# Gate and up products of a feed-forward by seven block products, the down product in chunks

**Profiler page.** One profiled execution on the slowest core, in us unless ns is written; L12 is line 12 of the kernel. 1 busy time (PEld: TensorE's weight loads), 2 busy tenths in 40 slices (PEclk: granted clock), 3 DMA queues, 4 the chain that ended last, 5 costly groups with the idle time before them and its releaser, 6 DMA issues. The chain is left out here.

```text
span 3174.6 us, 39298 instructions
## 1 busy us (share of the span) xinstructions
PE 3070.6 (97%) x15352; PEld 2478.9 (78%) x15352; DVE 1241.9 (39%) x1997; ACT 928.7 (29%) x1623; POOL 1391.7 (44%) x1074
## 2 busy tenths in 40 slices
PE   8999999989999999999999999999999999999998
PEld 5887777778777788887767888878888776788886
DVE  8466244746433222222375322332222237532233
ACT  4356442435453211103463211021110346421101
POOL 2443445524343545445341544454444434154542
PEclk8999999999999999999999999999999999999999
DMA  6222315213231222232110222222222221022222
GB/s 262 100 82 105 101 57 210 103 67 113 87 110 40 73 101 92 85 97 95 67 41 28 93 97 93 91 90 101 98 85 92 86 80 41 28 92 93 88 91 72
DMA packets 45861, 287.78 MB, mean 91 GB/s; under 512 B 5496, under 2 KB 6008, under 8 KB 18680
## 3 DMA queue, kind: packets, MB, share of 16 engines
q1 hardware_dynamic: 42480, 270.32, 24.2%
q10 hardware_dynamic: 3240, 15.53, 1.5%
HBM read 283.67 MB, written 2.16 MB: 90 GB/s over the span
## 5 line engine op out<-in xcount | busy, mean ns | idle before, releaser
L1926 POOL TENSOR_TENSOR w_parts<-w_raw,w_parts 128x512 fp32r<-128x512 f32 (+1 forms) x544 | 703.2, 1321 | 752.9 <-DVE w_parts L2061 702.4
L1986 PE MATMUL PS<-x_parts,w_parts 128*128 128x512 f32 x4224 | 961.1, 390 | 4.5 <-ACT x_parts L799 4.5
L1986 PEld LDWEIGHTS PS<-x_parts,w_parts 128*128 128x128 f32 x4224 | 793.4, 188 | 173.7 <-issue 5.3
L139 POOL TENSOR_TENSOR w_parts<-w_raw,w_parts 128x512 fp32r<-128x512 f32 x380 | 532.6, 1432 | 820.4 <-ACT w_parts L128 790.6
L369 PE MATMUL PS<-x_parts,w_parts 128*128 128x512 f32 x2784 | 698.6, 397 | 14.8 <-POOL w_parts L139 13.7
L369 PEld LDWEIGHTS PS<-x_parts,w_parts 128*128 128x128 f32 x2784 | 521.2, 189 | 135.5 <-POOL w_parts L139 17.8
L2027 PE MATMUL PS<-hidden_parts,w_parts 128*128 128x512 f32 x2112 | 482.9, 390 | 0.0
L2027 PEld LDWEIGHTS PS<-hidden_parts,w_parts 128*128 128x128 f32 x2112 | 396.2, 188 | 83.8 <-issue 1.9
L2068 DVE TENSOR_TENSOR ffn_buffers<-PS,ffn_buffers 128x512 f32<-128x512 f32 x88 | 60.9, 692 | 732.1 <-PE PS L1986 708.9
L128 ACT CAST w_parts<-w_raw 128x2048 fp32r<-128x2048 f32 (+1 forms) x92 | 172.1, 1870 | 140.6 <-PE PS L369 52.3
L2061 DVE CAST w_parts<-w_raw 128x2048 fp32r<-128x2048 f32 (+1 forms) x144 | 156.9, 1089 | 113.4 <-PE PS L2027 113.4
(11 more groups left out here) (396 smaller groups left out, 3116.2 us busy)
## 6 DMA issues: line engine op xcount, KB each, us to landing
w_raw<-in_w_gu SPq DMA_DIRECT2D x88, 1024.0 KB, 4.7
w_raw<-in_w_in SPq DMA_DIRECT2D x70, 1024.0 KB, 4.8
w_raw<-in_w_d SPq DMA_DIRECT2D x64, 704.0 KB, 4.0
w_raw<-in_w_out SPq DMA_DIRECT2D x24, 1024.0 KB, 4.8
m_all<-in_w_next SPq DMA_DIRECT2D x14, 1024.0 KB, 8.2
m_all<-in_w_gate SPq DMA_DIRECT2D x8, 1024.0 KB, 4.8
ssd_buffers<-decay_rows ACTq DMA_DIRECT2D x16, 512.0 KB, 3.9
m_all<-in_w_next ACTq DMA_DIRECT2D x2, 1024.0 KB, 14.1
```

What stands on the lines that cost most here:

```text
L139: last = pool.tensor_tensor(parts[:, self.slot(u), 1, at:to], raw[:, self.slot(u), at:to], parts[:, self.slot(u), 0, at:to].bitcast(F32), ...
L1926: last = pool.tensor_tensor(WP[:, b, 1, at:to], RAW[:, b, at:to], WP[:, b, 0, at:to].bitcast(F32), ALU.subtract)
L1986: return pe.matmul(PS[:, 2 * b + g, :], WP[:, slot(b), w, c:c + P], XS[:, x, k, :], start=start, stop=stop)
```

**Old kernel.**

| what | value |
|---|---|
| time, median of 3 runs | 3179.36 us (3177.45 to 3179.67) |
| span of the profiled execution | 3174.6 us |
| TensorE matmul busy | 3070.6 us (97%), 15352 matmuls |
| VectorE busy | 1241.9 us (39%) |
| ScalarE busy | 928.7 us (29%) |
| GpSimd busy | 1391.7 us (44%) |
| gate and up matmuls (L1986) | 4224, 961.1 us busy |
| down matmuls (L2027) | 2112, 482.9 us busy |
| DMA | 287.78 MB, mean 91 GB/s |

**Task.**

```python
D_MODEL, SEQ, DEPTH, D_FF = 1024, 512, 2, 2816
ALPHA = (2.0 * DEPTH) ** 0.25

def swiglu(x, wg, wu, wd):
    return (jax.nn.silu(x @ wg) * (x @ wu)) @ wd

def second_block(x, ...):
    for l in range(DEPTH):
        x = layer_norm(ALPHA * x + 0.5 * swiglu(x, ffn_wg[l, 0], ffn_wu[l, 0], ffn_wd[l, 0]), ln_g[l, 0], ln_b[l, 0])
        m = token_mix(x, w_in[l], w_out[l], ...)
        x = layer_norm(ALPHA * x + m, ln_g[l, 1], ln_b[l, 1])
        x = layer_norm(ALPHA * x + 0.5 * swiglu(x, ffn_wg[l, 1], ffn_wu[l, 1], ffn_wd[l, 1]), ln_g[l, 2], ln_b[l, 2])
    return x
```

**Change tried.** Six of the 22 hidden tiles stay as they were. The other 16 are taken in pairs: a pair's gate weights (1024 by 256) are one "quad", its up weights another. In a quad the weights are cut into two by two blocks of 512 by 128, and `X` into two by two blocks of 512 features by 256 tokens; seven block products (the form of Strassen and Winograd) stand in for the eight of the plain product. Each is 4 x 3 matmuls of 256 columns. VectorE makes the sums of weight blocks, their low parts and the combinations of results; ScalarE rounds. The combinations of `X` are made once per feed-forward.

The down product becomes five chunks of hidden tiles: four chunks of 4 tiles, whose 32 partial products of 12 matmuls are run two behind a tile or quad and added to `X`, and a last chunk of 6 tiles (8 products of 18 matmuls) at the end. The loops over units are unrolled, and the weights are laid out anew on the host to suit. In the diff below the allocation of buffers, the layout, and the old code that is removed (shown above) are left out.

```diff
-        KH = KF // 2
-        DN = KH * P
+        CONV = 6
+        PAIRS = (KF - CONV) // 2
+        QUADS = 2 * PAIRS
+        EARLY, FINAL = 4, 6
+        CHUNKS = (KF - FINAL) // EARLY
+        PARTIALS = CHUNKS * KD
+        HALF, QUARTER = T // 2, KD // 2 * P
+        SMALL = EARLY * P
+        FFN_UNITS = ([("tile", n) for n in range(CONV)] + [("quad", n) for n in range(QUADS)]
+                     + [("final", n) for n in range(KD // 2)])
+        NU = len(FFN_UNITS)
+        PRODUCTS = dict(tile=2, quad=7, final=2)
+
+        def partials_with(u):
+
+            first = 2 * (u - (CONV - 2))
+            return (first, first + 1) if 0 <= first < PARTIALS else None
...
+            def raw_free(self, u):
+
+                kind, q = FFN_UNITS[u]
+                return (self.sums, 8 + 6 * q + 5) if kind == "quad" else (self.low, self.cast_count(u))
...
+                    for u in range(2, NU):
+                        sp.wait_ge(*self.raw_free(u - 2))
+                        sp.dma_start(RAW[:, slot(u % 2), 0:self.size(u)], self.source(u)).then_inc(self.loaded[u % 2], 16)
+                        if u == 3:
+                            if half == 0:
+                                sp.wait_ge(*before.finished)
+                                sp.dma_start(par[:, 0:P2N], dr["par2"][self.l]).then_inc(self.s_par, 16)
+                        for d in partials_with(u - 1) or ():
+                            send_small(d)
...
+                    def hidden_low(n, tile):
+                        pool.wait_ge(self.hid_high, n)
+                        pool.tensor_tensor(hid(1, tile), pt[:, tile % 2, :], hid(0, tile).bitcast(F32),
+                                           ALU.subtract).then_inc(self.hid_low, 1)
+
+                    def small_low(d):
+                        pool.wait_ge(self.small_high, d + 1)
+                        pool.tensor_tensor(small_parts[:, d % 2, 1, :], small_raw[:, d % 2, :],
+                                           small_parts[:, d % 2, 0, :].bitcast(F32), ALU.subtract).then_inc(self.small_low, 1)
...
+                    def run_partial(d):
+                        c, m = divmod(d, KD)
+                        pe.wait_ge(self.small_low, d + 1)
+                        if d >= 2:
+                            pe.wait_ge(self.added, d - 1)
+                        for i in range(EARLY):
+                            k = (0, 1, 3, 2)[i] if c else i
+                            if m == 0 and i != 1:
+                                pe.wait_ge(self.hid_low, EARLY * c + max(i + 1, 2))
+                            for j, (w, x) in enumerate(passes):
+                                last = pe.matmul(PS[:, 6 + d % 2, :], small_parts[:, d % 2, w, k * P:(k + 1) * P],
+                                                 hid(x, EARLY * c + k), start=(i == j == 0), stop=(i == EARLY - 1 and j == 2))
+                        last.then_inc(self.partial, 1)
+
+                    def run_quad(u, q):
+                        b = slot(u % 2)
+                        kept_quarters = lambda i: lambda a, k: WP[:, b, a, i * QUARTER + k * P:i * QUARTER + (k + 1) * P]
+                        sum_quarters = lambda i: lambda a, k: more[:, b, a, i * QUARTER + k * P:i * QUARTER + (k + 1) * P]
+                        s1, a22, a11, a12 = (kept_quarters(i) for i in range(4))
+                        s3, s2, s4 = (sum_quarters(i) for i in range(3))
+                        part = lambda k0, t0: lambda a, k: XS[:, a, k0 + k, t0:t0 + HALF]
+                        b11, b21, b22 = part(0, 0), part(4, 0), part(4, HALF)
+                        n1, t2, n3, n4 = (lambda a, k, n=n: xt[:, a, n, k, :] for n in range(4))
+
+                        def multiply(w, x, n, first):
+                            for k in range(4):
+                                for i, (wa, xa) in enumerate(passes):
+                                    last = pe.matmul(bank(q, n), w(wa, k), x(xa, k), start=(first and k == 0 and i == 0),
+                                                     stop=(k == 3 and i == 2), skip_group_check=True)
+                            last.then_inc(self.product, 1)
+
+                        pe.wait_ge(*quad_sums(q, 5))
+                        if q < 2:
+                            pe.wait_ge(self.ready, CONV - 1 + q)
+                        else:
+                            d = (q - 2) // 2
+                            pe.wait_ge(*((self.ready, CONV + 3 * d + 1) if q % 2 else (self.activated, CONV + 3 * d + 1)))
+                        multiply(a11, b11, 0, True)
+                        pe.wait_ge(*quad_sums(q, 6))
+                        if q >= 2:
+                            pe.wait_ge(self.combined, 5 * (q - 2) + 4)
+                        multiply(s2, t2, 1, True)
+                        if q == 0:
+                            pe.wait_ge(self.ready, CONV)
+                        if q >= 2:
+                            pe.wait_ge(self.combined, 5 * (q - 2) + 5)
+                        multiply(s1, n1, 2, True)
+                        pe.wait_ge(self.combined, 5 * q + 1)
+                        multiply(s3, n3, 1, False)
+                        pe.wait_ge(self.copied, q + 1)
+                        multiply(a12, b21, 0, False)
+                        pe.wait_ge(self.combined, 5 * q + 2)
+                        multiply(a22, n4, 1, False)
+                        pe.wait_ge(self.combined, 5 * q + 3)
+                        multiply(s4, b22, 2, False)
+
+                    def run_final(u, n):
+                        b, kt = slot(u % 2), FINAL
+                        pe.wait_ge(self.low, self.cast_count(u))
+                        for e in range(2):
+                            m = 2 * n + e
+                            if m < 2:
+                                pe.wait_ge(self.combined, 5 * (QUADS - 1) + 4 + m)
+                            else:
+                                pe.wait_ge(self.added, PARTIALS + m - 1)
+                            for i in range(kt):
+                                k = i if i < kt - 2 else 2 * kt - 3 - i
+                                if m == 0 and i in (0, kt - 2, kt - 1):
+                                    pe.wait_ge(self.hid_low, KF - 2 + max(0, i - kt + 3))
+                                if m == KD - 1 and i == 4:
+                                    ln.first_sums(pe)
+                                for j, (w, x) in enumerate(passes):
+                                    at = (e * kt + k) * P
+                                    last = pe.matmul(PS[:, 4 + m % 2, :], WP[:, b, w, at:at + P], hid(x, KF - FINAL + k),
+                                                     start=(i == j == 0), stop=(i == kt - 1 and j == 2))
+                            last.then_inc(self.product, 1)
+                            if m == 2:
+                                ln.spread_shift(pe)
...
+                    for u in range(1, CONV):
+                        pe.wait_ge(self.low, u + 1)
+                        if u >= 2:
+                            pe.wait_ge(self.ready, u - 1)
+                        unit(u % 2)
+                        for d in partials_with(u) or ():
+                            run_partial(d)
+                    for u in range(CONV, NU):
+                        kind, n = FFN_UNITS[u]
+                        if kind == "quad":
+                            run_quad(u, n)
+                            for d in partials_with(u) or ():
+                                run_partial(d)
+                        else:
+                            run_final(u, n)
...
+                    def raw_high(u, q):
+                        b = slot(u % 2)
+                        act.wait_ge(*self.finished_with(u - 2))
+                        act.wait_ge(*quad_sums(q, 2))
+                        act.copy(WP[:, b, 0, :], RAW[:, b, :]).then_inc(self.wide, 1)
+
+                    def sums_high(u, q):
+                        act.wait_ge(*quad_sums(q, 4))
+                        act.copy(split3(more[:, slot(u % 2), 0, :], 3), sums).then_inc(self.wide, 1)
+
+                    def small_high(d):
+                        act.wait_ge(self.small_loaded[d % 2], 16 * (d // 2 + 1))
+                        if d >= 2:
+                            act.wait_ge(self.partial, d - 1)
+                        act.copy(small_parts[:, d % 2, 0, :], small_raw[:, d % 2, :]).then_inc(self.small_high, 1)
+
+                    def copy_first(q):
+                        act.wait_ge(*quad_product(q, 1))
+                        if q >= 2:
+                            act.wait_ge(self.combined, 5 * (q - 2) + 4)
+                        act.copy(firsts[:, q % 2, :], bank(q, 0)).then_inc(self.copied, 1)
...
+                        if q is not None:
+                            copy_first(q)
+                        if quad(u + 1) is not None:
+                            raw_high(u + 1, quad(u + 1))
+                            sums_high(u + 1, quad(u + 1))
```

(209 more changed lines are left out.)

129 lines of the change are left out of this document (84 added, 45 removed).

**Outcome.** Slower: a run takes 3.1% more time than it did.

The changed kernel takes 3275.0 us (median of 4 runs, 3270.5 to 3286.2) against 3179.5 us for the kernel before in the same comparison: ratio 1.0308, 95% interval 1.029 to 1.0327. It is 3% slower where 1.3% faster was forecast.

What follows compares the result with a forecast made beforehand. The prediction took TensorE to bound the kernel where the change acts: 3179 us, less 48 gained in the quads, plus 8 allowed for waits, gives 3139 us, between 3115 and 3172, with chance 0.78 of faster.

Steps and rivals of the forecast that it cites:

- What TensorE gains: In the quads: 84 matmuls of 256 columns take 10.15 us against 10.90 for 48 of 512; 48 us over 64 quads.
- VectorE within a quad: VectorE's new work per quad: at most 13.3 us at 685 ns per 512-wide operation, against 15.6 us on TensorE.
- a deadline of 4.4 us: In a quad: residual addition, four block additions (3.4 us) and one combination must finish before the third product ends; called close.
- The prediction's allowance: For the tight combination in the quads and the normalisation at the end: 2 us per feed-forward, 8 in all.
- The contrary case: In every quad VectorE's ordered chain runs late, TensorE waits 1.2 us or more: 29 us slower, 3208 us; chance of slower 0.15.
- the normalisation's vector work: At the end of each feed-forward: this work must fit into about 33 us of final products.

**Why the prediction was wrong.**

**The main cause.** Seven block products instead of eight were faster on TensorE, and two waits cost more than twice that gain. In the quads TensorE's fourth product waited for VectorE's first combination of results, because additions of weight blocks queued ahead of it were held up while GpSimd worked (1.66 us instead of 0.69); with only VectorE's order changed the kernel took 3182.4 us instead of 3275.0 (92.6 less), and with GpSimd's work beside the quads cut to 8 columns instead, so that most low parts of the down product were left out, 3186.9 (88.1 less). At the end of each feed-forward TensorE waited 8.3 us for a weight split that stood too late in GpSimd's queue; with that order alone changed, 3241.7 (33.4 less). With both orders changed it took 3144.3 us, 1.0% under the kernel before.

**What TensorE gains: right.** The prediction priced a quad's 84 matmuls of 256 columns at 10.15 us from matmuls of that width elsewhere, against 10.90 for the 48 of 512 columns, 48 us for 64 quads. Without waits a quad took 10.07 us, so (10.90 - 10.07) x 64 = 53 us. The down product's pieces cost what their matmuls cost: 24 in 5.47 us, 0.228 each.

**VectorE within a quad: the step that failed.** The prediction let VectorE's ordered work in a quad fit at 685 ns for each 512-wide operation, and GpSimd had no place in that sum. It gave 3.4 us to a residual addition and four block additions, and one combination after them, ahead of a deadline of 4.4 us, and called it close. The 685 ns came from an operation of the kernel before that never began while GpSimd was in one of its own, so it was the time beside a GpSimd idle at its start. In the change one event, the end of a piece's matmuls, starts the residual addition with the four block additions behind it, and, by way of ScalarE's rounding, GpSimd's split for a later piece. So the second addition took 1.66 us in all 64 quads, the third 1.67 in 24 of them and the fourth 1.64 in 12. In a plain quad the combination ended 4.97 us after the quad's first matmul; without the 0.97 us lost by one addition it would have been 4.0, in time. The wait was 0.56 us in 40 quads, 1.5 in 8 and 2.5 in the 12 where four GpSimd operations came in a row: 64.4 us listed in all.

The price of 1.66 us already stood in the trace of the kernel before. Another operation of the same shape with two inputs from SBUF, L1025 (shortest, median, longest in ns), took 0.69 us in the 8 starts with GpSimd idle and 1.67 in the 8 with GpSimd in an operation; the median of all 16, 1180 ns, is the time of none of them:

```profile
L1025 DVE TENSOR_TENSOR retention_buffers<-retention_buffers x16: 691/1180/1674, 57.3 to 612.0; 128x512 f32<-128x512 f32 x16
```

The listed waits understate the loss. The plain quad with 0.56 us listed took 10.88 us, 0.81 more than the 10.07 without waits, and 7 of the waits of 2.5 us were followed by a stretch at 0.50 of the clock (in one, 14 matmuls in 2.8 us, 0.2 each where 0.12 is usual). In all, the quads with their pieces took 259.8 to 262.1 us per feed-forward, and 237.9 once VectorE's order was changed. The prediction's allowance was 2 us per feed-forward for this and the end together; removing the quads' waits alone gave back 92.6 / 4 = 23 us per feed-forward, or 1.4 us per quad. The contrary case that it named, a wait of 1.2 us or more in every quad and 3208 us, had the place, the direction and nearly the price right, but it was given a chance of 0.15, and it left out the wait at the end.

The Trainium skill, "SBUF — State Buffer", section "Who interferes with whom", states that a VectorE instruction with two inputs in SBUF contends with a GpSimd instruction that reads SBUF, and that the port pair they share is "an exclusive lock". The trace agrees: the second addition lost 0.97 us of the 1.12 that GpSimd's operation still had to run at its start (medians of 64). The combination, which has one of its two inputs in PSUM, took 0.41 us whether GpSimd ran at its start (12 times) or not (52).

**The end of the quads: not seen.** The prediction asked whether the normalisation's vector work fits beside the final products. It never followed GpSimd's queue over the seam, where the first final weights, rounded 9 us before TensorE needed them, lay behind two hidden tiles that did not exist yet. That is 8.3 us in each of four feed-forwards, and with the weights' split put first the kernel was 33.4 us faster.

**The rest.** With both orders changed the gain is 33 us, not 53. In the last feed-forward of that kernel the six plain tiles and their four pieces took 78.4 us, 2.1 more than 6 x 10.90 + 10.95, and the final products 38.4 us up to the last matmul's start, some 2 more than the same matmuls and sums within the old down product (124.2 less 384 x 0.228 = 36.6). Of the 2.1, 1.5 are a wait for GpSimd's split of a plain tile's weights: four operations of it took 8.9 us while VectorE combined `X`, and 5.0 us for the tile before. Four times these 4 us is 16. From the first gate matmul to the start of the last down matmul, the four feed-forwards took 36 us less than before (1456.0 to 1419.9); what is missing from there to 33, about 3 us, lies outside them and was not traced to a line. So the allowance of 8 us was half of what the seams cost. For a kernel without the two waits 3139 would have been 5 us off, helped by a gain on TensorE that was 5 us larger than forecast.

**What to carry to other kernels.**

A duration read from a trace holds for the company that the operation had there: before moving work beside another engine, look which operations of both will run at the same time, and price a VectorE operation with two inputs from SBUF with the rest of GpSimd's running one added. Where a group of equal operations has two durations in a trace, as L1025 here, split it by what the other engine was doing. When a tight deadline hangs on one short operation in an ordered queue, put it ahead of the long ones that nobody waits for yet; here that was worth 92.6 us, and it left the contention in place. Follow every ordered queue over each seam between stages, also that of the engine that is busy only 38% of the time.

**What the runs showed of the hardware.**

- VectorE's operations with two inputs from SBUF and GpSimd's splits took turns; who came second took longer by nearly what was left of the other. An addition of 128x512 went from 0.69 to 1.66 us with 1.12 us of GpSimd's split left, the split from 1.29 to 1.69 with 0.53 us of an addition left. The wait lies inside the held operation's recorded duration: for the quads, TensorE's list of waits names VectorE alone.
- An operation with one tensor input from SBUF was held too: the scaling of the state, 128x512, took 0.42 us when GpSimd was free and 1.48 when it was not (medians of 8 and 16 starts). The combinations, with one input in SBUF and one in PSUM, were not held (0.41 us in both cases).
- Matmuls of 256 columns, each with its own load of weights, followed each other at 0.120 us, those of 512 columns at 0.227. So an eighth less arithmetic by halves of this width was 7.6% less time (10.07 against 10.90 us).
- The clock came down to 0.50 behind 7 of the 12 waits of 2.5 us in the quads, and the mean over the span fell from 0.989 to 0.981. With one of the two waits gone it was 0.982, with both gone 0.989 again.
